# Four modulation slices moved to GpSimd, two routed through the weight ring

### What does this kernel compute?

```python
def first_block(x, c, ada_w, ada_b, norm_g, ab_w_in, ab_w_out, ...):
    cs = jax.nn.silu(c)
    for layer in range(DEPTH):                       # DEPTH = 2
        mod = cs @ ada_w[layer] + ada_b[layer]
        shift, scale, gate = jnp.split(mod, 3, axis=-1)
        h = rms_norm(x, norm_g[layer]) * (1.0 + scale[:, None, :]) + shift[:, None, :]
        ...
        y = even_mixer(h, ...) if layer % 2 == 0 else odd_mixer(h, ...)
        x = x + gate[:, None, :] * y
    return rms_norm(x, final_g)
```

### What does the change do?

Slots `ada1_0` to `ada1_7` (the shift and the scale of the second layer) are no slots of TensorE any longer. Their numbers come as eight loads in another layout, each half of a slice of 512 columns. GpSimd multiplies each 128 x 512 piece by its column of `cs` and adds the pieces up in `raw`: 15 instructions of 128 x 512 for each slice, 60 in all. TensorE then sums the result over the partitions by four matmuls with a single moving column (`pe_mod`), and VectorE copies four columns. The four slices stand in TensorE's order at steps 4, 6, after the last step, and before `even_out2`. The pairs `ada0_8/9` and `ada0_10/11` stand at steps 5 and 8 (before: 0 and 2) and take their buffers in the ring of four, which holds all ordinary slots. Loads may be issued five places ahead of use and not six. The loads for GpSimd go into the three separate buffers, in SyncE's queue behind the named slots; from the fourth on each waits for GpSimd to have read an earlier one. The packing of the inputs follows; it lies outside the timed kernel.

```diff
@@ -42,9 +42,9 @@
 
 EVEN_TAIL = A_HEADS // 2 + B_HEADS + 2
 FILL = {
-    "even": {-1: ["even5"], 0: ["even6", "ada0_8", "ada0_9"], 1: ["even8"], 2: ["even13", "ada0_10", "ada0_11"],
-             3: ["even7", "ada1_4", "ada1_5"], 4: ["even9"], 5: ["even10", "ada1_6", "ada1_7"], 6: ["even11"], 7: ["even14"],
-             8: ["ada1_0", "ada1_1"], 9: ["even15"], EVEN_TAIL: ["ada1_2", "ada1_3"]},
+    "even": {-1: ["even5"], 0: ["even6"], 1: ["even8"], 2: ["even13"], 3: ["even7"], 4: ["even9", "mod1_0"],
+             5: ["even10", "ada0_8", "ada0_9"], 6: ["even11", "mod1_1"], 7: ["even14"], 8: ["ada0_10", "ada0_11"],
+             9: ["even15"], EVEN_TAIL: ["mod1_2"]},
     "odd": {0: ["odd1"], 1: ["odd6"], 2: ["odd2"], 3: ["odd7"], 4: ["odd3"], 5: ["odd8"], 6: ["ada1_10", "ada1_11"],
             7: ["odd9"]},
     "stick": {0: ["mk"], 1: ["mv"], 2: ["lora"], 3: ["k"], 4: ["v"]},
...
+MOD_LAST = "mod1_3"
...
-    add("even_out", 4)
+    names.extend(("even_out0", "even_out1", MOD_LAST, "even_out2", "even_out3"))
...
+MODS = [n for n in NAMES if "mod" in n]
+MOD_AFTER = ("even6", "even8", "even13", "even7", "even10", "even11", "even15", "even_out1")
+
+
+def mod_buffer(j):
+
+    return RING + (j + 1) % OWN
...
     for i, name in enumerate(NAMES):
+        if name in MODS:
+            out.append(None)
+            continue
         if i < len(HEAD_BUFFERS):
             b = HEAD_BUFFERS[i]
-        elif "ada" in name:
-            b = RING + own_n % OWN
+        elif "ada1" in name:
+            b = mod_buffer(2 * len(MODS) + own_n)
             own_n += 1
         else:
             b = ring_n % RING
             ring_n += 1
         before, uses = last.get(b, (-1, 0))
+        if "ada1" in name and own_n <= OWN:
+            before, uses = -1, uses + len([j for j in range(2 * len(MODS)) if mod_buffer(j) == b])
         out.append((b, uses + 1, before))
         last[b] = (i, uses + 1)
...
-EARLY_BY = 6
-LOADS = sorted(range(len(NAMES)), key=lambda i: (max(BUFFERS[i][2], i - EARLY_BY if i >= len(HEAD_BUFFERS) else -1), i))
+ROW = {i: row for row, i in enumerate(i for i, b in enumerate(BUFFERS) if b)}
+EARLY_BY = 5
+LOADS = sorted((i for i, b in enumerate(BUFFERS) if b),
+               key=lambda i: (max(BUFFERS[i][2], i - EARLY_BY if i >= len(HEAD_BUFFERS) else -1), i))
...
+        def mod_sum(n):
+
+            return raw[:, 2 * (n % 4):2 * (n % 4) + 2, 1:SEQ + 1]
...
+                elif i >= len(HEAD_BUFFERS) and b >= RING:
+                    sp.wait_ge(s["mod_read"].sem, mod_last_use(b))
+                sp.dma_start(weights(i), w_d[ROW[i]]).then_inc(landed[b], 16)
+                for j in mods_behind.get(i, ()):
+                    if j < OWN:
+                        before, _ = head_use[mod_buffer(j)]
+                        sp.wait_ge(slot_done, before + 1)
+                    else:
+                        sp.wait_ge(s["mod_read"].sem, j - OWN + 1)
+                    sp.dma_start(mod_weights(j), mod_d[j]).then_inc(landed[mod_buffer(j)], 16)
...
+        def dve_mod_columns(dve, name):
+
+            b = done(dve, name)
+            at = 4 * int(name[-1])
+            free(dve, nc.vector.tensor_copy(mod_raw[:, at:at + 4], b[:, 0:4]), name)
+
+        def pe_mod(pe, name):
+
+            n = MODS.index(name)
+            use = bank_use(name)
+            pe.eng.wait_ge(bank_free[use % NPJ], use // NPJ)
+            pe.eng.wait_ge(s["mod_read"].sem, 2 * n + 2)
+            for m in range(4):
+                last = matmul(bank_of(name)[:, m:m + 1], mod_sum(n)[:, m // 2, (m % 2) * P:(m % 2 + 1) * P],
+                              C("ones")[:, 0:1], m == 0)
+            last.then_inc(slot_done, 1)
+
+        def pool_mods(pool):
+
+            pool.eng.wait_ge(s["cond_ready"].sem, 1)
+            for n, name in enumerate(MODS):
+                if n >= 4:
+                    pool.eng.wait_ge(slot_done, IDX[MODS[n - 4]] + 1)
+                total = mod_sum(n)
+                for half in range(2):
+                    j = 2 * n + half
+                    _, head_uses = head_use[mod_buffer(j)]
+                    pool.eng.wait_ge(landed[mod_buffer(j)], 16 * (head_uses + j // OWN + 1))
+                    w = [mod_weights(j)[:, 2 * k * SEQ:(2 * k + 2) * SEQ] for k in range(4)]
+                    for k in range(4):
+                        ins = nc.gpsimd.tensor_scalar(w[k], w[k], cs[:, 4 * half + k:4 * half + k + 1], None, ALU.mult)
+                    pool.do(ins)
+                    terms = [k.rearrange("p (m t) -> p m t", t=SEQ) for k in w]
+                    if half:
+                        terms = [total] + terms
+                    for k in range(1, len(terms)):
+                        ins = nc.gpsimd.tensor_tensor(total, terms[0] if k == 1 else total, terms[k], ALU.add)
+                        if k < len(terms) - 1:
+                            pool.do(ins)
+                    pool.tell(ins, s["mod_read"])
...
             pe_split(pe, "even_out1", (y_high, yT_r), ks=range(KC // 2))
             for i in range(KC // 2):
+                if i == 2:
+                    pe_mod(pe, MOD_LAST)
...
             dve_mod_gate(dve, 0)
-            dve_mod(dve, 1)
             for i in range(KC // 2):
+                if i == 2:
+                    dve_mod_columns(dve, MOD_LAST)
+                    dve_mod(dve, 1)
...
+            pool_mods(pool)
```

More of the change, by code:

```diff
@@ L105, in is_split @@
 def is_split(name):
-    return not any(part in name for part in ("ada", "branch1", "ffn", "down"))
+    return not any(part in name for part in ("ada", "mod", "branch1", "ffn", "down"))
 SPLIT = [i for i, n in enumerate(NAMES) if is_split(n)]
@@ L115 @@
 HEAD_BUFFERS = [RING + i for i in range(OWN)] + list(range(RING)) + [RING]
+MODS = [n for n in NAMES if "mod" in n]
+MOD_AFTER = ("even6", "even8", "even13", "even7", "even10", "even11", "even15", "even_out1")
+def mod_buffer(j):
+    return RING + (j + 1) % OWN
 def buffers():
-    out, last, ring_n, own_n = [], {}, 0, 1
+    out, last, ring_n, own_n = [], {}, 0, 0
     for i, name in enumerate(NAMES):
+        if name in MODS:
+            out.append(None)
+            continue
         if i < len(HEAD_BUFFERS):
             b = HEAD_BUFFERS[i]
-        elif "ada" in name:
-            b = RING + own_n % OWN
+        elif "ada1" in name:
+            b = mod_buffer(2 * len(MODS) + own_n)
             own_n += 1
@@ L265 @@
            "gate_tanh", "h_first", "h_first_high", "mod_ready", "h_to_split", "hgrn_cross", "hgrn_crossed",
-           "hgrn_cleared", "hgrn_diff", "hgrn_f", "hgrn_factor", "hgrn_in", "hgrn_k", "hgrn_logf", "hgrn_merged", "hgrn_o",
+           "hgrn_diff", "hgrn_f", "hgrn_factor", "hgrn_in", "hgrn_k", "hgrn_logf", "hgrn_merged", "hgrn_o",
            "hgrn_out", "hgrn_q", "hgrn_scores", "hgrn_squares", "hgrn_sums", "hgrn_y", "inverse_level", "kk_floor",
@@ L269 @@
            "level_masked", "lora_acted", "lora_in", "lora_out", "low_shifted", "lx_copied", "lx_done", "merged",
-           "merged_high", "merged_low", "others_merged", "mixed", "moba_qk", "norm_root", "pair_done", "pair_out",
+           "merged_high", "merged_low", "mod_read", "others_merged", "mixed", "moba_qk", "norm_root", "pair_done", "pair_out",
            "rhs_copied", "rhs_done", "rotated", "rwkv_centred", "rwkv_dev", "rwkv_mean", "rwkv_var", "rwkv_y",
@@ L309, in __init__, with build @@
         self.sem, self.n = sem, 0
-def build(nc, x_d, w_d, vec_d, con_d, bias_d, lev_d, aux_d, row_d, out_d):
+def build(nc, x_d, w_d, mod_d, vec_d, con_d, bias_d, lev_d, aux_d, row_d, out_d):
     ctx = ExitStack()
@@ L634, in weights, with mod_weights, mod_last_use @@
             return ring[:, b] if b < RING else big2[:, (b - RING + 1) * SLOT:(b - RING + 2) * SLOT]
+        head_use = {}
+        for i_, b_ in enumerate(HEAD_BUFFERS[:BUFFERS.index(None)]):
+            head_use[b_] = (i_, BUFFERS[i_][1])
+        def mod_weights(j):
+            at = (mod_buffer(j) - RING + 1) * SLOT
+            return big2[:, at:at + SLOT]
+        def mod_last_use(b):
+            return max(j for j in range(2 * len(MODS)) if mod_buffer(j) == b) + 1
+        def mod_sum(n):
+            return raw[:, 2 * (n % 4):2 * (n % 4) + 2, 1:SEQ + 1]
         def matmul(out, lhsT, rhs, start=True, stop=True):
@@ L1049, in _ @@
                      IDX["L1out3"] + RING + 1: (rw[:, 0].rearrange("p h t -> p (h t)"), row_d, row_landed)}
+            mods_behind = {}
+            for j, name in enumerate(MOD_AFTER):
+                mods_behind.setdefault(IDX[name], []).append(j)
             for i in LOADS:
@@ L1059, in _ @@
                     sp.wait_ge(slot_done, before + 1)
-                sp.dma_start(weights(i), w_d[i]).then_inc(landed[b], 16)
+                elif i >= len(HEAD_BUFFERS) and b >= RING:
[8 more added lines that the diff above has]
+                    sp.dma_start(mod_weights(j), mod_d[j]).then_inc(landed[mod_buffer(j)], 16)
             for n, at in enumerate((0, 512, D + 512)):
```

(34 more changed lines are left out.)

### What does the profiler show before the change?

How to read it: one execution, slowest core, us unless ns; L and a number is a source line. 1 busy time by engine, 2 the same in 40 slices (tenths; PEclk the granted TensorE clock), 3 DMA queues, 4 the chain that set the end, 5 groups by cost and what they waited for, 6 DMA issues and landing times.

```text
span 1266.2 us, 24533 instructions
## 1 busy us (share of the span) xinstructions
PE 1241.9 (98%) x10376; PEld 1123.4 (89%) x10376; DVE 828.0 (65%) x1239; ACT 684.1 (54%) x886; POOL 99.1 (8%) x83
## 2 busy tenths in 40 slices
PE   6999999999999999999999999999999999999998
PEld 5998899879999999899888888999999999888886
DVE  3667856886866969766655545766868857555533
ACT  2556446765756567245544435756567345544433
POOL 0000000000000430230000000000430130000000
PEclk9999999999999999999999999999999999999999
DMA  9867665624544433225555554544442325555552
GB/s 383 299 259 277 253 232 189 259 100 160 168 140 167 167 134 134 70 101 176 190 172 194 185 185 168 168 159 164 152 152 101 102 100 183 177 190 189 176 170 96
DMA packets 35101, 222.91 MB, mean 176 GB/s; under 512 B 3888, under 2 KB 8240, under 8 KB 9264
## 3 DMA queue, kind: packets, MB, share of 16 engines
q1 hardware_dynamic: 31104, 215.97, 48.5%
q10 hardware_dynamic: 3888, 5.38, 1.3%
HBM read 220.28 MB, written 1.05 MB: 175 GB/s over the span
## 4 chain that ended last, share of the span: by engine, by line
PE 93%; DVE 3%; DMA 2%; ACT 1%; issue 1%; SPq 0%; POOL 0%; ACTq 0%; DVEq 0%
PE pj L637 62%; PE yv L637 14%; PE sc L637 10%; PE tp L637 4%; DVE ring_rounded L751 1%; PE tp L503 1%; DMA ring<-weights 1%; DMA xT<-x_t 1%; PE tp L2003 1%; DVE att_area L580 1%; ACT att_area L534 0%; ACT probsT L1669 0%; DVE att_area L605 0%; ACT w_split L742 0%; DVE big L1876 0%
## 5 line engine op out<-in xcount | busy, mean ns | idle before, releaser
L751 DVE TENSOR_TENSOR ring_rounded<-ring,w_split 128x2048 fp32r<-128x2048 f32 x106 | 248.2, 2347 | 59.5 <-ACT w_split L742 57.3
L2240 DVE TENSOR_TENSOR ring_rounded<-ring,big_rounded 128x2048 fp32r<-128x2048 f32 x66 | 151.3, 2293 | 107.4 <-ACT big_rounded L2116 107.2
L742 ACT CAST w_split<-ring 128x2048 fp32r<-128x2048 f32 x106 | 202.2, 1908 | 31.8 <-PE pj L637 22.5
L637 PE MATMUL pj<-h_split,w_split 128*128 128x256 f32 x1264 | 172.1, 286 | 0.2 <-ACT w_split L2498 0.2
L637 PE MATMUL pj<-h_split,ring_rounded 128*128 128x256 f32 x1264 | 165.3, 281 | 1.3 <-DVE ring_rounded L751 1.3
L637 PEld LDWEIGHTS pj<-h_split,w_split 128*128 128x128 f32 x1264 | 156.2, 189 | 6.3 <-issue 5.1
L637 PEld LDWEIGHTS pj<-h_split,ring_rounded 128*128 128x128 f32 x1264 | 155.7, 188 | 2.9 <-DVE ring_rounded L751 2.1
L2116 ACT CAST big_rounded<-ring 128x2048 fp32r<-128x2048 f32 x66 | 126.2, 1911 | 50.2 <-PE pj L637 44.8
L637 PE MATMUL pj<-hT_rounded,w_split 128*128 128x256 f32 x1136 | 146.0, 280 | 0.0
L637 PEld LDWEIGHTS pj<-hT_rounded,w_split 128*128 128x128 f32 x1136 | 139.2, 188 | 0.0
L637 PE MATMUL sc<-big_rounded 128*128 128x512 f32 x176 | 67.8, 391 | 0.0
(11 more groups left out here) (379 smaller groups left out, 2127.2 us busy)
## 6 DMA issues: line engine op xcount, KB each, us to landing
ring<-weights SPq DMA_DIRECT2D x180, 1024.0 KB, 4.9
big<-weights SPq DMA_DIRECT2D x20, 1024.0 KB, 7.8
first_block<-biases ACTq DMA_DIRECT2D x26, 192.0 KB, 4.4
first_block<-biases SPq DMA_DIRECT2D x6, 192.0 KB, 10.8
xT<-x_t SPq DMA_DIRECT2D x1, 1024.0 KB, 9.7
con<-constants SPq DMA_DIRECT2D x1, 897.0 KB, 6.6
aux<-small SPq DMA_DIRECT2D x1, 832.0 KB, 10.9
out_t<-scr SPq DMA_DIRECT2D x3, 256.0 KB, 2.4
```

The costliest lines, as they stand in the source:

```text
L637: return nc.tensor.matmul(out, lhsT, rhs, start=start, stop=stop, skip_group_check=True)
L742: act.post(nc.scalar.copy(w_split[:, w % 2], ring[:, in_ring(idx)]), s["w_high"])
L751: dve.post(nc.vector.tensor_tensor(ring_r[:, at], ring[:, at], w_split[:, w % 2].bitcast(F32), ALU.subtract), s["w_low"])
L2240: dve.tell(nc.vector.tensor_tensor(w_low(t, i), w, value(w_high(i)), ALU.subtract), s["ffn_low"])
```

### How long did it take before?

| what | before |
|---|---|
| median of three executions | 1266.9 us (1266.61 to 1268.36) |
| the profiled execution's own time | 1268.02 us |
| span in its trace | 1266.2 us |
| TensorE (matmul) busy | 1241.9 us, 98% |
| VectorE, ScalarE, GpSimd busy | 65%, 54%, 8% |
| chain of waits that ended last | TensorE 93%, VectorE 3%, DMA 2% |
| slot load into the ring, issue to landing | 4.9 us in the median |
| even attention with its fill | about 67 to 160 us of the span |
| granted TensorE clock | 0.998 of full speed |

### What was predicted before the run?

TensorE was taken to bound the kernel where the change acts: 7.8 us of pairs go, 4.0 us of sums come, 0.7 us of gaps are added, net minus 3.1 us. Predicted 1263.8 us, range 1260.5 to 1269.

### Did it help?

The kernel now needs 0.72% more time.

The kernel after the change takes 1276.7 us in the median (1275.39 to 1278.33, four executions) against 1267.63 us for the kernel before beside it. The ratio is 1.0072, with a 95% interval of 1.0055 to 1.009: 9.1 us slower.

The account below looks back on a forecast made before the run.

Parts of the forecast that it names:

- TensorE's own work: Even attention: four modulation pairs leave TensorE, 7.8 us; four sums over the partitions come, 4.0 us; together minus 3.8 us.
- as long as nothing else becomes late: Condition on the gain: where TensorE is busy throughout, 80 to 95 and 110 to 130 us, work leaving it saves time.
- in time: GpSimd's 60 instructions, at a mean of 1.5 us, end near 158 us; the last sum is wanted at about 173 us.
- the feared wait of 10 us before `even_out2`: Strongest opposite way: GpSimd needs 1.9 us or more each, TensorE waits some 10 us, time 1273 us; slower: 0.19.
- The ring: Two pairs in the ring shorten the lead of even11, even14 and even15; ScalarE waits some 5 us each; 0.7 us new gaps.
- some microseconds of slack: TensorE's slack at ScalarE's ring-load waits, said to be less with the pairs of steps 0, 2 and 3 gone.
- The sum: TensorE's balance over the changed stretch: minus 3.8 us of work, 0.7 us of new gaps, net minus 3.1 us.

### Why was the prediction wrong?

The forecast was 1263.8 us, 3.1 us less than before; measured are 9.1 us more. The main cause of this slowdown is the route of the two pairs `ada0_8/9` and `ada0_10/11` through the ring of four buffers. With them, the load of `even11` can start only when `even9` is done, and so on for the next slots. ScalarE, which makes each slot's high part in its fixed order ahead of the exponentials, waited 20.4 us for four loads where it waited for none before; TensorE ran into gaps of up to 3.0 us and, after the gaps of 2.15 and 2.98 us, into stretches at the lower of its two clock levels. With the pairs taking no buffer the kernel fell from 1276.7 to 1270.2 us, and it stayed at 1270.35 us when the same 4 MB were loaded elsewhere; with this part alone added to the kernel before, the time rose from 1267.0 to 1275.2 us. By its trace some 1.7 us of this last rise are another thing: one load (`even9`), whose buffer comes free as early as before, came late in SyncE's queue, where loads may be issued five places ahead and not six. In the kernel after this shorter lead costs nothing that shows: with the pairs out of the ring and five places kept, ScalarE waited for no ring load.

The second cause is GpSimd's arithmetic, which slows VectorE. Without it the kernel after took 1271.8 us, 4.9 us less; without both it took 1265.5 us, 2.1 us under the kernel before. So the account is 2.1 us gained, 6.3 to 6.5 us lost to the ring and 4.7 to 4.9 us lost to VectorE; it comes to the measured 9.1 us because its parts are differences of the same four times. The prices belong to this order of the slots: the same arithmetic added to the kernel before cost 2.4 us there.

Point by point:

- TensorE's own work was forecast as 7.8 us less and 4.0 us more. That held: a pair takes 1.95 us, a sum over the partitions 0.95 to 1.03 us. Without the two causes the odd layer starts 3.5 us earlier, and at 292 us of the span the lead is still 3.5 us. The spans of the two traces differ by 2.7 us and the medians by 2.1 us; where the rest goes was not traced, and executions of the kernel before alone lie 2.7 us apart (1266.26 to 1268.95 us).
- That what leaves TensorE leaves the time "as long as nothing else becomes late" held up to step 5 (4.5 us ahead). The condition failed after it.
- GpSimd was forecast to need 76 to 115 us for its 60 instructions and to end between 144 and 183 us, in time. It needed 102.8 us and ended at 175.0 us, 5.8 us before its last sum was taken up. So a mean of 1.71 us and not the 1.5 us by which it was to end near 158 us. In time, and the feared wait of 10 us before `even_out2` did not come; but the margin is in part luck, as TensorE was itself late. With the pairs out of the ring GpSimd ended at 169.73 us and its last sum came up at 173.62 us. With its arithmetic left out as well, TensorE came to that sum at 169.03 us, so had nothing else been late GpSimd would have ended about when it was needed.
- The ring was the mis-sized term, and the step that failed first. The mechanism was named, with ScalarE waiting some 5 us for each of three loads (`even11`, `even14`, `even15`), and priced at 0.7 us of new gaps. ScalarE waited for four, 20.4 us in all, and it costs 6.3 to 6.5 us. The load that was not listed is `even_out0`, which takes the buffer of `even14`; the longest gap, 2.98 us, stands behind it. The price was guessed from TensorE's "some microseconds of slack" instead of being followed through: in one step ScalarE has the high part (1.9 us), four exponentials with their readouts (3 us) and a copy to do, VectorE's scaling comes behind them, and TensorE's next products wait for both.
- A term was missing altogether, and this step failed too: that VectorE becomes slower while GpSimd computes. The prediction looked at whether GpSimd ends in time, and not at what it does to its neighbour. Scaling by a column went from 354 to 675 ns, scaling and adding from 484 to 1150 ns; without GpSimd's arithmetic both came back (354 and 485 ns), and with the same arithmetic on spare memory in the kernel before they rose again (668 and 774 ns) and the time by 2.4 us.
- The sum had no term for TensorE's clock. After the gap of 2.98 us that ends at 156.46 us a run of 16 matmuls took 3.77 us against 2.06 us; the granted clock from 150 to 165 us was 0.89. Together such matmuls cost some 3.3 us. With the pairs out of the ring and gaps of at most 1.4 us the granted clock was 1.00 from 130 to 165 us. A gap of some length does not always bring this: with the ring's part alone in the kernel before, gaps of 2.38 and 2.35 us were followed by matmuls at full speed, and the kernel was 8.1 us slower all the same.

### What carries over to other kernels?

When a buffer ring gets additional users, count for each load how many slots lie between the release of its buffer and its first reader on any engine, above all on an engine that works in order ahead of the critical one; a load that was always early became a wait of 3.7 to 6.6 us there, about its landing time. When idle GpSimd time is to be used, look first at the instructions of VectorE that will run beside it: those with a column as scalar, or with two inputs, both in SBUF, are to be priced at the slowed duration (here 354 to 675 ns and 484 to 1150 ns). And where three engines work for TensorE in turn, the slack of one step has to be read from its chain through all of them before a term is called small: of ScalarE's 20.4 us of waits 6.3 to 6.5 us reached the time, of some 20 us by which VectorE's work grew 4.7 to 4.9 us.

### What did the runs show of the hardware?

VectorE and GpSimd hold each other up instruction by instruction, unevenly. VectorE's and then GpSimd's timeline of the kernel after, 111.7 to 115.3 us (start, duration, instructions):

```profile
111.79 2.36 DVE L622 TENSOR_SCALAR att_area<-att_area,stat 128x256 f32<-128x256 f32 x2
114.18 0.17 DVE L613 RECIPROCAL stat<-stat 128x2 f32<-128x2 f32 x1
114.38 0.90 DVE L615 TENSOR_SCALAR stat<-stat,cols 128x2 f32<-128x2 f32 x1
```

```profile
110.50 4.76 POOL L1979 TENSOR_TENSOR raw<-raw,big 128x512 f32<-128x512 f32 x3
```

Two instructions of 354 ns fill 2.36 us here, and one over two elements a lane takes 0.90 us, while a reciprocal between them keeps its 0.17 us. So the loss is a wait per instruction, and many short instructions suffer most: from 60 to 200 us the subtraction over 2048 elements a lane, with both inputs in SBUF, grew only from 2291 to 2447 ns in the mean. Operations that read PSUM (the scores with their bias, 424 ns) did not change at all. GpSimd pays too: its multiplication takes 1569 ns in the median and 3709 ns at the most.

The Trainium skill, in SBUF — State Buffer, section "Who interferes with whom", states this as an exclusive lock on a port pair that both engines share, taken by VectorE's two-port modes and by VectorE instructions with two SBUF inputs beside a GpSimd instruction that reads SBUF; whoever comes first holds it for the whole instruction. The traces agree as to which instructions slow (`tensor_scalar` and `scalar_tensor_tensor` in SBUF) and which don't (those with a PSUM input), and as to both sides being held up.
